# Last stage of a fused block: scale on ScalarE into PSUM, shift added by TensorE, stores from SyncE

### Which function is being tuned?

```python
x = _layer_norm(ALPHA * x + (1.0 + g1) * mix, ln1_g, ln1_b)
u2 = x * (1.0 + sc2) + sh2
# per block of 128 rows sorted by expert
h = jax.nn.silu(xb @ wg[e]) * (xb @ wu[e]);  y = h @ wd[e]
# f = w1 * y[row1] + w2 * y[row2] for each token
z = ALPHA * x + (1.0 + g2) * f
out = (z - z.mean(-1)) * rsqrt(z.var(-1) + eps) * ln2_g + ln2_b
```

### Which lines change?

In combine ScalarE multiplies (z - mean) * ln2_g by 1/root into a PSUM buffer, TensorE adds ln2_b there by two rank-one matmuls per bank (high and low part), ScalarE copies the sum to SBUF, and SyncE stores it. Two PSUM buffers take turns. Beside that, GpSimd issues the first two w_out loads one pooling group earlier, clears retired semaphores earlier and stores the last x1 tile after the second block's fetch; in an expert step ScalarE issues the zero fill first and the y store after the weight copies; TensorE transposes the second block between the first gate and up projections.

```diff
 # front, gpsimd: the u_split wait and two w_out loads move into half 0, before group CG - 1
 # mix, gpsimd
-            store_x1(NT - 1)
+            for s in persist["retired"]:
+                pool.sem_clear(s)
             pool.wait_ge(scatter, 16 * 2 * NT)
+            return lambda: store_x1(NT - 1)
 # experts, gpsimd
             fetch(1, 0, 1, ..., first=True)
+            last_x1()
 # experts, scalar step
                 if last_before is not None:
+                    clear(b - 1, 1 - half)
+                    take(b - 1, 1 - half)
+                    choose(act, last_before, lambda: split_hi(e, DOWN))
                     store(b - 1, 1 - half)
-                    choose(act, last_before, lambda: split_hi(e, DOWN))
 # experts, tensor first_step
                 project(gate_ps[:], GATE, 0, gate_done)
+                pe.wait_ge(x_hi_done, 1)
+                transpose_x(1, 1, 0)
                 project(up_ps[:], UP, 0, up_done)
-                transpose_x(1, 1, 0)
 # combine, scalar
-            def store(t):
-                act.wait_ge(n_done, t + 1)
-                act.dma_start(out_t[t], no[t % NBUF][:]).then_inc(stored[t % NBUF], 16)
+            def scale(t):
+                act.wait_ge(rstd_done, t + 1)
+                act.wait_ge(n_half, t + 1)
+                if t < 2:
+                    act.wait_ge(b_ready, 4)
+                else:
+                    act.wait_ge(n_done, t - 1)
+                nc.scalar.activation(o_ps[t % 2][:], no[t % NBUF][:], ACT.Copy, scale=rstd[t % 2][:, 0:1]).then_inc(o_scaled, 1)
+
+            def take(t):
+                act.wait_ge(o_done, t + 1)
+                nc.scalar.activation(no[t % NBUF][:], o_ps[t % 2][:], ACT.Copy).then_inc(n_done, 1)
             # loop over t: weights, square, root, then
+                if t >= 1:
+                    scale(t - 1)
                 if t >= 2:
-                    store(t - 2)
-            store(NT - 2)
-            store(NT - 1)
+                    take(t - 2)
+            scale(NT - 1)
+            take(NT - 2)
+            take(NT - 1)
+        def sync(sp):
+            for t in range(NT):
+                sp.wait_ge(n_done, t + 1)
+                sp.dma_start(out_t[t], no[t % NBUF][:]).then_inc(stored[t % NBUF], 16)
 # combine, vector
             def finish(t):
                 dve.wait_ge(root_done, t + 1)
+                if t >= 2:
+                    dve.wait_ge(o_scaled, t - 1)
                 nc.vector.reciprocal(rstd[t % 2][:], root[t % 2][:]).then_inc(rstd_done, 1)
-                dve.wait_ge(rstd_done, t + 1)
-                dve.wait_ge(n_half, t + 1)
-                nc.vector.scalar_tensor_tensor(out=no[n][:], in0=no[n][:], scalar=rstd[t % 2][:, 0:1], in1=ln_b[:],
-                                               op0=ALU.mult, op1=ALU.add).then_inc(n_done, 1)
 # combine, tensor
+            def add_shift(t):
+                pe.wait_ge(o_scaled, t + 1)
+                for part in range(2):
+                    at = slice(part * 512, (part + 1) * 512)
+                    nc.tensor.matmul(o_ps[t % 2][:, at], ones_r[:], b_hi[:, at], start=False, stop=False, skip_group_check=True)
+                    ins = nc.tensor.matmul(o_ps[t % 2][:, at], ones_r[:], b_lo[:, at], start=False, stop=True, skip_group_check=True)
+                ins.then_inc(o_done, 1)
             for t in range(NT):
                 n = t % NBUF
+                if t >= 2:
+                    add_shift(t - 2)
                 pe.wait_ge(diag_done, t + 1)
...
+            add_shift(NT - 2)
+            add_shift(NT - 1)
```

More of the change, by code:

```diff
@@ L781, in gpsimd @@
             if half:
-                pool.wait_ge(u_split, 2 * CPH)
-                for k in range(2):
-                    pool.dma_start(wo_part(k), w_out[k]).then_inc(wo_raw_in[k % 2], 16)
                 for k in range(KD):
@@ L792, in gpsimd @@
             for g, s in [(g, None) for g in range(CG)] if half == 0 else [(0, None), (1, None)] + PARTS:
+                if half == 0 and g == CG - 1:
+                    pool.wait_ge(u_split, 2 * CPH)
+                    for k in range(2):
+                        pool.dma_start(wo_part(k), w_out[k]).then_inc(wo_raw_in[k % 2], 16)
                 now = pp[:, g % 2, :]
@@ L1762, in sync, with gpsimd @@
                 sp.dma_start(xa[t], x1_dram.rearrange("(t p) d -> t p d", p=P)[t]).then_inc(xa_in, 16)
-        def gpsimd(pool):
+        def gpsimd(pool, last_x1):
             def fetch(b, q, half, at, first=False):
@@ L1796, in h_high, with clear, take @@
                 nc.scalar.activation(h_hi[:], hT_ps[:], ACT.Copy).then_inc(h_hi_done, 1)
+            def clear(b, half):
+                later = y_t[bass.ds(b + NE, 1)].rearrange("a p d -> (a p) d")
+                act.wait_ge(y_out[half], (b - half) * 16 + 32)
+                act.dma_start(later, zero_row.broadcast_to([P, D])).then_inc(y_out[half], 16)
+            def take(b, half):
+                act.wait_ge(y_done, b + 1)
+                nc.scalar.activation(yo[half][:], y_ps[:], ACT.Copy).then_inc(yo_done, 1)
             def store(b, half):
[L1799 to L1802, removed]
                 act.wait_ge(yo_done, b + 2)
-                act.dma_start(dst, yo[half][:]).then_inc(y_out[half], 16)
-                later = y_t[bass.ds(b + NE, 1)].rearrange("a p d -> (a p) d")
-                act.dma_start(later, zero_row.broadcast_to([P, D])).then_inc(y_out[half], 16)
+                act.dma_start(y_t[bass.ds(b, 1)].rearrange("a p d -> (a p) d"), yo[half][:]).then_inc(y_out[half], 16)
             def step(b, half, e, last, e_before, last_before):
@@ L1977, in combine_phase @@
         squares = sb("squares", [P, D])
+        f32r = mybir.dt.float32r
+        ones_r = sb("ones_r", [1, P], f32r)
+        b_hi, b_lo = sb("b_hi", [1, D], f32r), sb("b_lo", [1, D], f32r)
         diag = [[sb(f"diag{n}{j}", [P, P]) for j in range(2)] for n in range(NBUF)]
@@ L1985, in combine_phase @@
         row_ps = ctx.enter_context(nc.psum_tensor("row_ps", [P, D], f32))
+        o_ps = [row_ps, ctx.enter_context(nc.psum_tensor("o_ps", [P, D], f32))]
         f_ps = [ctx.enter_context(nc.psum_tensor(f"f_ps{n}", [P, D], f32)) for n in range(2)]
@@ L1999, in combine_phase @@
         n_half = sem("n_half")
+        o_scaled = sem("o_scaled")
+        o_done = sem("o_done")
+        b_ready = sem("b_ready")
         n_done = sem("n_done")
@@ L2048, in scalar @@
                 nc.scalar.activation(root[t % 2][:], spread[t % 2][:], ACT.Sqrt, scale=1.0 / D, bias=eps_col[:, 0:1]).then_inc(root_done, 1)
+                if t >= 1:
+                    scale(t - 1)
                 if t >= 2:
-                    store(t - 2)
-            store(NT - 2)
-            store(NT - 1)
+                    take(t - 2)
[6 more added lines that the diff above has]
+                sp.dma_start(out_t[t], no[t % NBUF][:]).then_inc(stored[t % NBUF], 16)
             for n in range(NBUF):
-                act.wait_ge(stored[n], 16 * NT // NBUF)
+                sp.wait_ge(stored[n], 16 * NT // NBUF)
         def vector(dve):
@@ L2064, in vector @@
             dve.wait_ge(s_row, 1)
-            link(nc.vector.tensor_copy(g2_row[:], row_ps[:]))
+            nc.vector.tensor_copy(g2_row[:], row_ps[:]).then_inc(b_ready, 1)
             dve.wait_ge(s_rows, 32)
+            nc.vector.memset(squares[0:1, 0:P], 1.0).then_inc(ch, 1)
+            nc.vector.tensor_copy(b_hi[:], ln_b[0:1, :]).then_inc(ch, 1)
+            dve.wait_ge(ch, 2)
+            nc.vector.tensor_copy(ones_r[:], squares[0:1, 0:P]).then_inc(b_ready, 1)
+            nc.vector.tensor_tensor(out=b_lo[:], in0=ln_b[0:1, :], in1=b_hi[:].bitcast(f32), op=ALU.subtract).then_inc(b_ready, 1)
+            dve.wait_ge(b_ready, 3)
             def finish(t):
-                n = t % NBUF
                 dve.wait_ge(root_done, t + 1)
+                if t >= 2:
+                    dve.wait_ge(o_scaled, t - 1)
                 nc.vector.reciprocal(rstd[t % 2][:], root[t % 2][:]).then_inc(rstd_done, 1)
-                dve.wait_ge(rstd_done, t + 1)
-                dve.wait_ge(n_half, t + 1)
-                nc.vector.scalar_tensor_tensor(out=no[n][:], in0=no[n][:], scalar=rstd[t % 2][:, 0:1], in1=ln_b[:],
-                                               op0=ALU.mult, op1=ALU.add).then_inc(n_done, 1)
             for t in range(NT):
@@ L2103, in tensor @@
             ins.then_inc(s_row, 1)
+            def add_shift(t):
[5 more added lines that the diff above has]
+                ins.then_inc(o_done, 1)
+            pe.wait_ge(b_ready, 3)
+            for bank in range(4):
+                at = slice(bank % 2 * 512, (bank % 2 + 1) * 512)
+                ins = nc.tensor.matmul(o_ps[bank // 2][:, at], ones_r[:], b_hi[:, at], start=True, stop=True)
+            ins.then_inc(b_ready, 1)
             for t in range(NT):
                 n = t % NBUF
+                if t >= 2:
+                    add_shift(t - 2)
                 pe.wait_ge(diag_done, t + 1)
```

(7 more changed lines are left out.)

### What does the profiler show before the change?

How to read it: one execution, slowest core, us unless ns; L and a number is a source line. 1 busy time by engine, 2 the same in 40 slices (tenths; PEclk the granted TensorE clock), 3 DMA queues, 4 the chain that set the end, 5 groups by cost and what they waited for, 6 DMA issues and landing times.

```text
span 1672.0 us, 24892 instructions
## 1 busy us (share of the span) xinstructions
PE 1516.9 (91%) x7219; PEld 1230.9 (74%) x7220; DVE 1091.5 (65%) x1284; ACT 730.4 (44%) x909; POOL 251.2 (15%) x304
## 2 busy tenths in 40 slices
PE   2999899999799997489999999999999999999474
PEld 2888688886588886368888888878888888887331
DVE  7665523448578889734745558677786846766299
ACT  2331321116311223234735458676786735765143
POOL 0001500123101222211010001001011010110261
PEclk9999999999899998599999999999999999999698
DMA  9475335765955872364957779989898959888895
GB/s 372 170 265 188 133 106 192 269 223 186 330 189 189 189 156 97 113 212 168 403 189 266 268 295 411 401 319 411 329 412 343 400 208 375 313 321 323 313 307 192
DMA packets 144809, 440.89 MB, mean 264 GB/s; under 512 B 15787, under 2 KB 42675, under 8 KB 141942
## 3 DMA queue, kind: packets, MB, share of 16 engines
q1 hardware_dynamic: 98240, 302.52, 49.5%
q0 software_dynamic: 22224, 71.62, 12.3%
q10 hardware_dynamic: 24294, 66.08, 10.6%
HBM read 373.29 MB, written 91.52 MB: 278 GB/s over the span
## 4 chain that ended last, share of the span: by engine, by line
PE 73%; DVE 13%; DMA 5%; issue 5%; ACT 2%; ACTq 1%; DVEq 0%; POOL 0%; POOLq 0%; SPq 0%
PE gate_ps L1912 5%; PE y_ps L1924 5%; PE gate_ps L1914 5%; PE up_ps L1912 5%; PE gate_ps L1913 5%; PE up_ps L1914 5%; PE y_ps L1925 5%; PE y_ps L1926 5%; PE up_ps L1913 5%; PE h_ps L868 5%; PE h_ps L870 4%; PE h_ps L869 4%; PE mm_ps L1555 3%; PE xT_ps L1898 2%; PE mm_ps L1557 2%
## 5 line engine op out<-in xcount | busy, mean ns | idle before, releaser
L1685 DVE TENSOR_TENSOR wx_lo<-stage,wx_hi 128x1024 fp32r<-128x1024 f32 x384 | 444.1, 1220 | 99.1 <-ACT wx_hi L1680 98.9
L1680 ACT ACTIVATE wx_hi<-stage 128x1024 fp32r<-128x1024 f32 x384 | 375.2, 1052 | 57.5 <-issue 42.4
L868 PE MATMUL h_ps<-u_hi,w_in_hi 128*128 128x512 f32 x376 | 159.0, 423 | 6.6 <-DVE u_lo L560 5.8
L1912 PE MATMUL gate_ps<-wx_hi,xe_hi 128*128 128x512 f32 x376 | 150.3, 400 | 7.9 <-DVE xe_lo L1855 6.0
L1924 PE MATMUL y_ps<-wx_hi,h_hi 128*128 128x512 f32 x376 | 147.5, 392 | 10.0 <-DVE h_lo L1860 10.0
L1912 PE MATMUL up_ps<-wx_hi,xe_hi 128*128 128x512 f32 x376 | 151.1, 402 | 0.0
L1914 PE MATMUL gate_ps<-wx_hi,xe_lo 128*128 128x512 f32 x376 | 148.4, 395 | 0.0
L1913 PE MATMUL gate_ps<-wx_lo,xe_hi 128*128 128x512 f32 x376 | 148.2, 394 | 0.0
L870 PE MATMUL h_ps<-u_hi,w_in_lo 128*128 128x512 f32 x376 | 148.0, 394 | 0.0
L869 PE MATMUL h_ps<-u_lo,w_in_hi 128*128 128x512 f32 x376 | 147.6, 393 | 0.0
L1925 PE MATMUL y_ps<-wx_lo,h_hi 128*128 128x512 f32 x376 | 147.2, 391 | 0.0
(11 more groups left out here) (275 smaller groups left out, 2728.2 us busy)
## 6 DMA issues: line engine op xcount, KB each, us to landing
stage<-in_w_exp SPq DMA_DIRECT2D x384, 512.0 KB, 9.5
slots<-in_w_ada SPq DMA_DIRECT2D x48, 512.0 KB, 6.4
y_dram<-yo ACTq DMA_DIRECT2D x47, 512.0 KB, 6.6
y_dram<-zero_row ACTq DMA_DIRECT2D x47, 512.0 KB, 8.6
slots<-in_conv_t SPq DMA_DIRECT2D x16, 1024.0 KB, 5.4
w_raw<-in_w_in SPq DMA_DIRECT2D x24, 512.0 KB, 6.2
mix_spill<-slots ACTq DMA_DIRECT2D x16, 512.0 KB, 5.7
wo_spill<-x_raw POOLq DMA_DIRECT2D x16, 512.0 KB, 4.1
```

The lines of the kernel that those rows point to most:

```text
L868: nc.tensor.matmul(bank_of(n)[:], h, u_hi[:, k, at], start=(k == 0), stop=False)
L1680: nc.scalar.activation(w_hi[:, i, :], stage[:, i, :], ACT.Copy).then_inc(hi_done[matrix], 1)
L1685: nc.vector.tensor_tensor(out=w_lo[:, i, :], in0=stage[:, i, :], in1=w_hi[:, i, :].bitcast(f32), op=ALU.subtract).then_inc(lo_done[matrix], 1)
L1912: nc.tensor.matmul(out, x_hi[:, k, :], w_hi[:, i, at], start=(k == 0), stop=False)
```

### How fast was the old version?

| what | value |
| --- | --- |
| median of 3 runs | 1675.36 us (1673.15 to 1675.53) |
| the profiled execution's own time | 1673.62 us |
| span of its profile | 1672.0 us |
| busy share PE, DVE, ACT, POOL | 91%, 65%, 44%, 15% |
| last expert matmul; last matmul of the GT2 row | 1560.92; 1567.83 us |
| first, last product of combine start | 1579.17, about 1653.1 us |
| last VectorE pass of combine | 1667.58 us, 1.28 us long |
| expert matmul 128x512 fp32r, start to start | 0.22 us |
| ScalarE copy yo<-y_ps 128x1024 | 1.02 us |
| second block: ids load, gather, transposes | 706.43 (5.12), 712.36 (4.54), 716.94 us |
| granted clock 1605 to 1630 us | 1.00, PE busy 17.47 of 25 us |

### What happened to the run time?

New time over old: 1.0643, so slower.

The changed kernel takes 1783.35 us, median of 4 runs (1780.22 to 1786.08), against 1675.44 us before: a ratio of 1.0643, with an interval of 1.0619 to 1.0668. The profiled execution took 1786.08 us, its span is 1784.4 us.

The account below looks back on a forecast made before the run. The prediction took a serial ring of 10.2 us per last-stage tile, plus a falling TensorE clock, to bound the kernel: 1675.4 + 70 + 42 + 3 - 5 = 1785 us; it predicted 1784 us, range 1742 to 1812.

Parts of the forecast that it names:

- The ring and its length: Last stage: each tile runs serially from product through VectorE and ScalarE to shift, 10.2 us instead of 5.18, 70 us more.
- The clock: Last stage: TensorE idles about 5.6 us per tile, its clock falls, costing 3 to 4.6 us a tile, 42 to 64 in all.
- What VectorE no longer does: Last stage: the change takes the last 1.28 us pass from VectorE, which bounded the 5.18 us tile before.
- The part outside the last stage: Start of the experts: earlier second-block fetch and its transposes between the two projections save about 5 us.
- the other reorderings: Outside the last stage: the reorderings besides the second block's fetch and transposes lie off the path, no gain counted.
- The term for the second block: Start of the experts: its fetch no longer waits for the last x1 store, transposes stand between projections; about 5 us less.
- The last stage as a whole: Last stage: 70 us from lost look-ahead, 42 from the falling clock and 3 at the end, 115 us more.
- the clock term: Last stage: matmuls slowed by the falling clock add 42 to 64 us; the forecast sum used 42.
- The end: End of the last stage: scaling, two copies and additions follow the last square instead of two VectorE passes, about 3 us more.
- The upper end of the range: Whole kernel: 1812 us if the TensorE clock is always at half.
- The rival forecast: Last stage: engines overlap despite the order, ScalarE's 4.6 us sets the tile, kernel 1662 us; chance of faster 0.02.

### Why was the prediction right, and which of its terms were off?

The main cause of the 6.4% is the place of one call in TensorE's order. TensorE adds the shift of tile t-2 before it starts the product of tile t. The addition needs ScalarE's scaling of t-2, which stands behind the square of t-1, which needs the product of t-1. So no product can start while the tile before it is still on VectorE or ScalarE. With the addition moved behind the product, and all the new work kept, the kernel took 1667.68 us instead of 1783.35. A tile of the last stage takes 13.61 us instead of 5.18: 5.0 us of the difference are the broken look-ahead at full clock, 3.4 us are TensorE's clock, which falls in the idle gap of each tile.

Point by point:

- **The ring and its length: right.** Forecast was a ring of product, VectorE, square, root, scaling and shift, 10.2 us at full clock in place of 5.18 us. With the clock held up by extra matmuls in the gap the five steps measure 3.74 + 2.72 + 1.47 + 1.15 + 1.12 = 10.20 us. Small errors of the terms cancel in it: square to scaling was put at 1.57 us and took 1.47, since the scaling starts before the root's full 0.29 us are over, and the two hand-overs were 0.13 us shorter in sum; the shift was put at 0.9 and took 1.12, since its first matmul and its last took 0.34 and 0.31 us to the next start instead of 0.22.
- **The clock: right.** Forecast was that the idle gap of 5.6 us lets the clock fall in each ring, at a price of 3 to 4.6 us a tile. The gap measured 5.38 us, the granted clock was 0.61 in 1625 to 1700 us, and the ring was 13.61 us, 3.41 more than at full clock. With 20 extra matmuls in each gap TensorE stood at 1.00 in 1600 to 1625 us and the kernel fell from 1783.35 to 1738.22 us, so the clock is 45 us of the loss. The Trainium skill, "TensorE: Matmul & The Clock Gate", section "HAM oscillation — how this bites in real kernels", describes the same pattern: a wait of a few us between two groups of matmuls brings the clock down, and the next group starts at the low clock every time. The trace agrees, with 0.43 us between two shift matmuls in every ring against 0.23 us in the kernel with the addition behind the product, where TensorE idles only 0.62 us at a time. The same page, section "What's actually happening", says that the low clock is the default and activity lifts it; the kernel with the extra matmuls agrees, 45 us faster with more work.
- **What VectorE no longer does: right, and worth nothing here.** The pass of 1.28 us is gone, but VectorE was waiting 9.62 us in each tile. Even in the kernel with the addition behind the product the tile is 5.10 us and not the 3.9 us of VectorE's remaining passes, as the ring over two tiles sets it, with TensorE's own work just below.
- **The part outside the last stage: mis-sized.** It was put at 5 us of gain, for the second block's fetch and its transposes, and the other reorderings at nothing, as lying off the path. Alone, with the old last stage, the part took the kernel from 1676.09 (median of 7 runs) to 1659.06 us, ratio 0.9901 (0.9869 to 0.9933), 17 us. The term for the second block came out about right: from the first block's gate projection to the second's it is 3.9 us less in that kernel (17.72 instead of 21.66 us) and 4.4 us less in the changed kernel (17.25). The step that failed is that the other reorderings lie off the path: TensorE's idle time before the last down projection of the experts fell from 9.07 to 7.40 us with them. Where the rest of the 17 us comes from stays open. The time ahead of the first block varies by 7 us between kernels with the same code there, and no single reordering was tried alone. The first product of the last stage started at 1566.88 to 1571.16 us in the four kernels with the new order and at 1579.17 and 1584.05 us in the two with the old one.
- **The last stage as a whole: a little more than forecast.** Against the kernel that has the same code ahead of it and the old last stage, the new one costs 1783.35 - 1659.06 = 124 us; the two profiles of the changed kernel and the kernel before give 121.4 us (117.6 + 4.6 - 0.8), and put 9.0 us of gain ahead of it. Forecast were 70 + 42 + 3 = 115, with the clock term at the low end of its 42 to 64 us: 3.0 us a tile, where 3.41 were measured. The end was put at 3 us and took 4.6 us (14.39 instead of 9.79 us from the last zo). The shortfall here and the unforeseen gain outside nearly cancel. That 1784 us stands so close to 1783.35 is therefore luck; what was right is the ring and the fall of the clock. The upper end of the range, 1812 us, is also 5 us above what its terms give (1675.4 + 70 + 64 + 3 - 5 = 1807).
- **The rival forecast.** An overlap in spite of the order did not come. Where the order allows it, in the kernel with the addition moved, the time is 1667.68 us, against 1662 us that the rival had; still 8.6 us above the kernel with the old last stage. The zo passes of tiles 1 to 15 take 71.4 us there against 72.5, so a tile gains 0.1 us, and the end gives back 4.9 us; another 4.3 us of the two profiled executions lie ahead of the first product (1571.16 and 1566.88 us), where the code is the same, so they belong to the spread between executions.

That a lost look-ahead alone makes the stage slow is shown without any of the new work: the kernel before with one added wait, product of tile t after the root of tile t-1, took 1748.96 us instead of 1676.09.

### What carries over to other kernels?

When work on a late result is put into an in-order engine's queue ahead of an early step of the next tile, follow that result back: if it needs the tile just before, the look-ahead of the whole pipeline is gone, whatever the number of buffers. Put such follow-up work behind the next early step. On TensorE the broken look-ahead cost twice here, as the gaps (5.38 us in the changed kernel, 4.46 us with the added wait) also brought the clock down in each tile. Filling such a gap with matmuls whose result nobody reads gave back 45 us; closing it gave back 116.

### What did the runs show of the hardware?

- Adding 20 matmuls a tile made the changed kernel 45 us faster (1783.35 to 1738.22 us), with the granted clock at 1.00 (1600 to 1625 us) instead of 0.61 (1625 to 1700 us). Gaps of 5.38 us and of 4.46 us brought the clock down in every tile; gaps of 1.51 us in the kernel before and of 0.62 us with the addition behind the product left it at 1.00. A short gap is no safe sign, though: in two tiles of the kernel with the extra matmuls the clock fell after gaps of 1.46 and 0.92 us behind these small matmuls.
- After such a gap the clock came back late: in the changed kernel the shift matmuls (0.43 us apart) and the first two product pairs of the tile (2.08 and 1.92 us) still ran at 1.2 GHz and only the last of its four pairs (1.02 us) ran at 2.4 GHz throughout, so TensorE did more than half of the tile's work at the low clock.
- A loop of semaphore clears between a store and a fetch on GpSimd is not free: in the kernel before, 4.2 us passed from 700.65 to 704.87 us with one clear every 0.07 us and nothing else in the chain.
